# Value products of causal attention with the probabilities as the stationary operand

### What does this kernel compute?

```python
def mla_causal(q, k, v):                       # 8 heads, q and k 96 wide, v 64 wide
    ...
        s = jnp.einsum('bhqd,bhkd->bhqk', qi, kt).astype(jnp.float32) * scale
        ...
        s = jnp.where(mask[None, None], s, -1e30)
        pr = jax.nn.softmax(s, axis=-1).astype(vt.dtype)
        return jnp.einsum('bhqk,bhkd->bhqd', pr, vt)
```

### What was edited?

The value products are turned round. The probabilities, 128 keys by 128 queries, become the loaded operand, and 65 columns move: 64 of values and one of ones. The result has queries on the partitions, for each of the two query blocks 65 columns in the same bank (only the first product into the bank clears it). A full step has eight such products, a half step four. The normalisation then works with one sum per partition: a reciprocal of two columns and a product of two times 64 columns with them, into a new buffer `OS`, which holds the 16 query blocks with the 64 + 64 features of a pair of heads. To get the features back on the partitions, a fourth kind of item, "o", turns two blocks of `OS` on PE (two transposes) and DVE copies them to `mla3`. There are 32 of them, one for each pair of heads and group; each is due two steps after its group's last value product in the odd head, and the list of items is sorted anew to take them in. `ready`, the count of items that scores must wait for, is worked out again from the new places, and POOL's wait for all items becomes a wait for the last projection.

```diff
--- before.py
+++ after.py
@@ -779,7 +779,8 @@
     am = A.bf(8 * 128)
     am3 = am.rearrange("p (i q) -> p i q", i=8)
     PTS = [A.bf(1024) for _ in range(3)]
-    rden = [A.f32(256) for _ in range(2)]
+    OS = A.bf(NOWN * 128).rearrange("p (b d) -> p b d", b=NOWN)
+    rden = A.f32(4)
     kvn = A.f32(2)
     qn = A.f32(3)
     gnw = A.f32(4)
...
@@ -827,9 +829,8 @@
             items.append(("q", 2 * hp + 1, tt))
             ready[(2 * hp + 1, 2 * tt)] = len(items)
             ready[(2 * hp + 1, 2 * tt + 1)] = len(items)
-    NIT = len(items)
     PRO = ready[(0, 1)]
-    done_by = [0] * NIT
+    done_by = [0] * len(items)
     for g in range(2, NG):
         lo, hi = ready[(0, g - 1)], ready[(0, g)]
         t0, t1 = max(0, (g - 1) * g - 4), g * (g + 1) - 4
@@ -842,8 +843,18 @@
             lo, hi = ready[(2 * hp + 1, 7)], ready[(2 * hp + 2, 7)]
             for n, w in enumerate(range(lo, hi)):
                 done_by[w] = PER * (2 * hp + 1) + 66 * n // (hi - lo)
-    for w in range(1, NIT):
+    for w in range(1, len(items)):
         done_by[w] = max(done_by[w], done_by[w - 1])
+    made = [(done_by[w], w, it) for w, it in enumerate(items)]
+    for hp in range(4):
+        for g in range(NG):
+            made.append((min(first_step(2 * hp + 1, g + 1) + 1, NT - 1), len(items), ("o", hp, g)))
+    made.sort(key=lambda m: m[:2])
+    place = {it: w + 1 for w, (t, n, it) in enumerate(made)}
+    ready = {hg: place[items[n - 1]] for hg, n in ready.items()}
+    items = [it for t, n, it in made]
+    done_by = [t for t, n, it in made]
+    NIT = len(items)
 
     def items_at(t):
 
@@ -893,7 +904,7 @@
             ins = e.tensor_scalar(out=w_o3[:, k, :], in0=w_o3[:, k, :], scalar1=gnw[:, k:k + 1], scalar2=None, op0=ALU.mult)
         ins.then_inc(g_wo, 1)
 
-        e.wait_ge(v_it, NIT)
+        e.wait_ge(v_it, ready[(7, 7)])
         for k in range(5, 8):
             e.dma_start(out=wg3[:, k, :], in_=wg_src[:, k, :]).then_inc(d_wg, 16)
         for k in range(4):
@@ -925,6 +936,10 @@
                     t = slice((4 * i + j) * 128, (4 * i + j + 1) * 128)
                     for kc in range(2):
                         ins = e.matmul(ps[:, j * 128:(j + 1) * 128], lhsT=ck3[:, kc, t], rhs=wkv4[:, kc, 1, 128 * h:128 * h + 128], start=(kc == 0), stop=(kc == 1))
+            elif kind == "o":
+                e.wait_ge(v_on, 8 * (2 * h + 1) + i + 1)
+                for b in range(2):
+                    ins = e.transpose(out=ps.bitcast(BF16)[:, b * 128:(b + 1) * 128], in_=OS[:, 2 * i + b, :], identity=ident)
             else:
                 for kc in range(3):
                     ins = e.matmul(ps, lhsT=wq4[:, kc, h, :], rhs=cq3[:, kc, i * 512:(i + 1) * 512], start=(kc == 0), stop=(kc == 2))
@@ -956,8 +971,9 @@
             n = width(t)
             acc = banks[4 + r % 2]
             for j in range(4):
-                ins = e.matmul(acc[0:96, 256 - n:256], lhsT=VS[h % 3][:, 4 * kc + j, :], rhs=PTS[t % 3][:, j * n:(j + 1) * n],
-                               start=(kc == 0 and j == 0), stop=(last(t) and j == 3))
+                for b in range(2 - n // 128, 2):
+                    ins = e.matmul(acc[:, b * 128:b * 128 + 65], lhsT=PTS[t % 3][:, j * n + b * 128 + n - 256:j * n + b * 128 + n - 128],
+                                   rhs=VS[h % 3][:, 4 * kc + j, 0:65], start=(kc == 0 and j == 0 and b == 0), stop=(last(t) and j == 3))
             ins.then_inc(p_pv, 1)
 
         e.wait_ge(v_cs, 4)
@@ -1016,6 +1032,8 @@
                 p4 = ps.rearrange("p (j a d) -> p j a d", j=4, a=2)
                 e.tensor_copy(out=VS[(2 * h) % 3][:, 4 * i:4 * i + 4, 0:64], in_=p4[:, :, 0, :])
                 e.tensor_copy(out=VS[(2 * h + 1) % 3][:, 4 * i:4 * i + 4, 0:64], in_=p4[:, :, 1, :]).then_inc(v_it, 1)
+            elif kind == "o":
+                e.tensor_copy(out=mla3[:, h, i * 256:(i + 1) * 256], in_=ps.bitcast(BF16)[:, 0:256]).then_inc(v_it, 1)
             else:
                 e.tensor_tensor(out=QT3[:, h % 2, c], in0=ps, in1=cs[:, c], op=ALU.mult).then_inc(v_it, 1)
 
@@ -1024,15 +1042,12 @@
             r = 8 * h + g
             a = h % 2
             e.wait_ge(p_pv, t + 1)
-            if r >= 2:
-                e.wait_ge(v_on, r - 1)
-            acc = banks[4 + r % 2]
-            rd = rden[r % 2]
-            cv.mark(e.reciprocal(out=rd[0:32, :], in_=acc[64:96, 0:256]))
+            acc3 = banks[4 + r % 2][:, 0:256].rearrange("p (b d) -> p b d", b=2)
+            rd = rden[:, 2 * (r % 2):2 * (r % 2) + 2]
+            cv.mark(e.reciprocal(out=rd.unsqueeze(2), in_=acc3[:, :, 64:65]))
             cv.settle()
-            cv.mark(e.tensor_copy(out=rd[32:64, :], in_=rd[0:32, :]))
-            cv.settle()
-            e.tensor_tensor(out=mla3[64 * a:64 * a + 64, h // 2, g * 256:(g + 1) * 256], in0=acc[0:64, 0:256], in1=rd[0:64, :], op=ALU.mult).then_inc(v_on, 1)
+            e.tensor_tensor(out=OS[:, 2 * g:2 * g + 2, 64 * a:64 * a + 64], in0=acc3[:, :, 0:64], in1=rd.unsqueeze(2).to_broadcast([128, 2, 64]),
+                            op=ALU.mult).then_inc(v_on, 1)
 
         for w in range(PRO):
             item(w)
```

### Where does the old version spend its time?

One profiled execution on the slowest core, in us unless ns is written; L12 is line 12 of the kernel. 1 busy time (PEld: TensorE's weight loads), 2 busy tenths in 40 slices (PEclk: granted clock), 3 DMA queues, 4 the chain that ended last, 5 costly groups with the idle time before them and its releaser, 6 DMA issues. The chain is left out here.

```text
span 1913.1 us, 34840 instructions; the slowest of 8 cores (1895.4 to 1913.1 us)
## 1 busy us (share of the span) xinstructions
PE 1711.7 (89%) x11872; PEld 1063.5 (56%) x11872; DVE 881.5 (46%) x1716; ACT 986.3 (52%) x1474; POOL 465.0 (24%) x521
## 2 busy tenths in 40 slices
PE   0599999999949999999999999876999999999998
PEld 0255555555527888888888878432444444444433
DVE  0277677677657474275256332385122222121233
ACT  1445545545416888978978889533112122221243
POOL 2366656656440000000000310234001010010134
PEclk9999999999969999999999999876899999999999
DMA  8544444444160000000000736567713031130662
GB/s 210 179 112 111 112 110 112 111 110 111 24 84 2 2 2 2 2 2 2 1 2 2 121 50 104 147 209 169 145 28 133 1 109 51 28 132 1 176 220 111
DMA packets 55161, 159.56 MB, mean 83 GB/s; under 512 B 15408, under 2 KB 17456, under 8 KB 51760
## 3 DMA queue, kind: packets, MB, share of 16 engines
q1 hardware_dynamic: 35440, 116.11, 18.8%
q0 software_dynamic: 19552, 41.23, 13.7%
HBM read 162.37 MB, written 33.55 MB: 102 GB/s over the span
## 5 line engine op out<-in xcount | busy, mean ns | idle before, releaser
L984 ACT ACTIVATE arena<-ps 128x1024 bf16<-128x1024 f32 x576 | 534.5, 975 | 99.5 <-PE ps L945 72.4
L256 PE MATMUL ps<-arena 128*128 128x512 bf16 (+2 forms) x1920 | 378.2, 353 | 86.0 <-DVE arena L570 65.2
L945 PE MATMUL ps<-arena 128*128 128x256 bf16 (+1 forms) x2304 | 354.0, 266 | 13.3 <-ACT arena L984 10.9
L959 PE MATMUL ps<-arena 128*96 128x256 bf16 (+1 forms) x2304 | 335.9, 267 | 0.4 <-DVE arena L1035 0.4
L256 PEld LDWEIGHTS ps<-arena 128*128 128x128 bf16 x1920 | 183.6, 98 | 265.1 <-issue 103.4
L945 PEld LDWEIGHTS ps<-arena 128*128 128x128 bf16 x2304 | 207.8, 97 | 84.8 <-issue 44.2
L959 PEld LDWEIGHTS ps<-arena 128*96 128x96 bf16 x2304 | 248.5, 123 | 7.7 <-issue 1.4
L1031 DVE RECIPROCAL arena<-ps 32x256 f32<-32x256 f32 x64 | 112.2, 1753 | 172.3 <-PE ps L959 171.7
L1393 ACT ACTIVATE arena<-ps 128x512 f32<-128x512 f32 x88 | 52.6, 598 | 247.4 <-PE ps L1322 247.4
L1320 PE MATMUL ps<-arena 128*128 128x512 bf16 x704 | 173.1, 388 | 1.9 <-DVE arena L1463 1.7
L1443 DVE TENSOR_TENSOR arena<-arena,ps 128x512 bf16<-128x512 f32 x88 | 60.6, 689 | 243.4 <-ACT arena L1393 243.4
(11 more groups left out here) (202 smaller groups left out, 2125.2 us busy)
## 6 DMA issues: line engine op xcount, KB each, us to landing
arena<-x_all SPq DMA_DIRECT2D x80, 512.0 KB, 3.9
arena<-x_turned POOLq DMA_DIRECT2D x16, 1024.0 KB, 8.8
hs<-arena SPq DMA_DIRECT2D x28, 512.0 KB, 3.2
arena<-hs SPq DMA_DIRECT2D x28, 512.0 KB, 5.5
arena<-w_in SPq DMA_DIRECT2D x8, 1360.0 KB, 14.2
out<-arena SPq DMA_DIRECT2D x16, 512.0 KB, 2.6
end<-arena SPq DMA_DIRECT2D x12, 512.0 KB, 4.0
arena<-end SPq DMA_DIRECT2D x12, 512.0 KB, 13.8
```

The lines of the kernel that those rows point to most:

```text
L256: ins = e.matmul(bank[:, 0:ncols], lhsT=xt[:, kc, t], rhs=w_in3[:, kc, c0:c0 + ncols], start=(kc == 0), stop=(kc == 7))
L945: ins = e.matmul(ps[:, c0:c0 + n], lhsT=KTS[h % 3][:, blk * 128:(blk + 1) * 128], rhs=QT3[:, h % 2, q], start=True, stop=(kc < 2 * g))
L959: ins = e.matmul(acc[0:96, 256 - n:256], lhsT=VS[h % 3][:, 4 * kc + j, :], rhs=PTS[t % 3][:, j * n:(j + 1) * n], start=(kc == 0 and j == 0 ...
L984: e.activation(out=PTS[t % 3][:, 0:n], in_=pairs[t % 2][:, 0:n], func=AF.Exp).then_inc(a_exp, 1)
```

### What were the times without the change?

| what | us |
|---|---|
| median of 3 runs | 1906.82 |
| lowest, highest run | 1905.29, 2036.31 |
| profiled execution | 1914.7 |
| its span (first to last instruction, slowest core) | 1913.1 |
| the eight cores' spans | 1895.4 to 1913.1 |

### Faster or slower?

New time over old: 0.9786, so faster.

The changed kernel takes 1865.78 us (median of 5 runs, 1862.27 to 2009.21), the kernel before in the same comparison 1906.68. The ratio is 0.9786, 95% interval 0.9772 to 0.9800: faster by 40.9 us, against a forecast of 30.4. The profiled execution took 1865.08 us.

The account below looks back on a forecast made before the run. The exponential-and-scores loop was taken to bound attention steps without items, PE those with them. 22.7 + 4.0 + 2.6 + 2 + 1 - 1.9 = 30.4 us off the 1906.8 median gave 1876 us, range 1855 to 1908.

Parts of the forecast that it names:

- value products, all heads: Attention on PE: cheaper value products save 22.7 us in heads 1, 3, 5, 4.0 in head 0, 2.6 at Q items.
- normalisation inside the stage: DVE in the attention: some 2 us less, 64 times, nearly all hidden; 2 us back near the start, between 0 and 4.
- turned outputs: 32 transpose items on PE: hidden alone in a step, nine sharing with a V item lose 1.9 us; bank costed at nothing.
- end of the stage: Last normalisation to the mix: some 1.9 us given back, some 0.9 added by transposes, copy and hand-offs; 1 us gained.
- The floor and the loop: Attention steps without an item: exponential, scores and hand-offs take 1.92 us per two steps; cheaper value products gain nothing there.
- The pair's price: One weight load plus 65-column value product on PE: 35 ns taken, between bounds of 28 and 55.
- The item cycle: Two attention steps on PE with a projection item between: 2.00 us instead of 2.21, saving 0.21 an item.
- the chain: Loop through an item between two score groups: exponential, hand-offs, scores, values, item, scores, together 3.085 us.
- No gain: Rival: value product pairs on PE keep 55 ns because loads set the pace; 1907 us, no gain or little 0.15.
- the loads in series: Rival: PE's loads run one behind another at 97 ns a pair; 2060 us, slower by this or the clock 0.06.
- the slower clock: Rival: PE's clock falls from 2.4 to 1.2 GHz, adding 0.4 us a loop; part of the slower chance 0.06.
- All items hidden: Rival: free time in attention steps takes up items wholly, odd heads at the floor; 1852 us, gain past 38 us 0.19.

Follow-up runs that it names:

- short_norm: The kernel before with a two-column reciprocal, no copy and a product with constants (outputs left unnormalised); ratio 0.990 to the kernel before, attention stage 620.8 us.
- no_turn: The changed kernel without the transposes and copies that turn the outputs back (result not the reference's); ratio 0.975 to the kernel before, attention stage 593.5 us.
- split_own: The changed kernel with K and V items cut in two, Q in three, and turned outputs in their own accumulator's bank; 1858.12 us, ratio 0.971 to the kernel before.
- long_norm: The changed kernel with the old-length reciprocal and copy put back ahead of the short ones, results unused; ratio 1.012 to the kernel before, attention stage 652.8 us.
- late_weights: The changed kernel with POOL's weight loads held back to the end of the attention; no ratio, runs 1991.63 to 2108.68 us, head 7 at 71.2 to 71.3.

### Why was the prediction right in direction and place, and where it was off?

| term | forecast | measured | by |
|---|---|---|---|
| value products, all heads | 29.3 | 27.3 | short_norm to no_turn |
| normalisation inside the stage | 2 | 13.5 | before to short_norm |
| turned outputs | -1.9 | -1.4 | no_turn to changed |
| end of the stage | 1 | 1.5 | 3.96 to 2.49 |
| sum | 30.4 | 40.9 | medians: 40.9 |

- *The floor and the loop: right.* Two steps without an item stay at 1.92 us, and head 7 gained nothing.
- *The pair's price: the lower bound was the better choice.* Predicted 35 ns of 28 to 55; measured 30. The 7 ns added for loads with less cover were not there.
- *The item cycle: right.* Predicted 2.00, or 1.975 at 28 ns; two cycles in a row took 2.03 and 1.92, 1.975 in the mean. split_own shows that the chain was the cause.
- *The value products' sum: right to 2 us with the short normalisation.* With the long one they give 21.8, 7.5 less than forecast. With the short one their 22.7 for the odd heads came out as 19.8 without turned outputs, the Q items of the even heads as 2.6 for 2.0, head 0 as 5.4 for 4.7 with its Q items.
- *The normalisation: this term failed.* The prediction held that "nearly all were hidden" because DVE was busy 56 of 84 us, and took 2 us at the start. It stood in the way in every odd head: item evictions behind a 1.75 us reciprocal kept PE waiting, 9.3 us in the three by the starts of the items on core 3, and short_norm measured 13.5 in the stage. A busy share cannot show this; it says how much DVE works, not what stands behind a long instruction when PE comes. The prediction had seen the pattern once, in the earlier trace rows, and taken it for a matter of the start.
- *The turned outputs: near in size by two errors that offset each other.* The forecast was 0.63 an odd head (1.9 in three), all of it for steps shared with a V item; measured are 0.45, of which 0.26 is the item bank, which was costed at nothing, so that 0.19 is left for the rest. That they would wait for the normalisation mattered only with a long one (long_norm).
- *Head 7: a miss of 0.9 in the mean*, in the weight traffic, which the prediction costed at nothing; it had said 71 to 72, and it is up to 73.9 by core.
- *The rivals.* No gain fell with the 30 ns; the loads in series fell with the same row, and the slower clock with the 1.00 of the windows, but for a few us on core 1 (below). All items hidden did not come about with this change (odd heads 75.1 over a floor of 71.8, where near 77 was forecast), but nearly did in split_own.

The time lies inside the range, with a gain over 2%, to which the prediction gave 0.19. It got there by a term that none of the rivals named, so that the range held it is luck: its low end was drawn for items hidden in the step's free time.

### What carries over to other kernels?

Before a short task on another engine is called hidden, look in the waits view for what stands behind it in that engine's queue: here one long instruction ahead of an eviction stalled the matrix engine while the other engine was idle a third of the time. Read short stalls from start to start, as the waits listed were 5.9 us of 9.3. A matmul with few moving columns is worth having only where the matrix engine's own work ends the wait; once it no longer does, the next gain is in the order, by cutting what stands in the chain, and each part issued earlier needs its own free buffer first. Undo each part of a change that has two (here the products and the normalisation): their shares were 2 to 1 with the normalisation taken first and near even the other way round, and the sum had next to nothing for it.

### What did the runs show of the hardware?

PE's stream now has eight pairs a step for four, and it stalled where weight transfers run. Core 7 stands between 1107.82 and 1109.75 in order of time:

```profile
1109.75 0.19 PE L975 MATMUL ps<-arena 128*128 128x65 bf16 x1 [1.74 <-issue]
```

A packet of the queue that brings instructions begins at 1107.31 and takes 1.10 us; the DMA view of 1106 to 1111 (packets, MB, share of 16 engines):

```profile
q0 software_dynamic: 161, 0.81, 103.0%
q8 instruction: 1, 0.02, 1.4%
```

On core 1 a stall of 1.92 us at 1116.27 follows such a packet too, begun at 1115.38. Of the stalls of 0.5 us or more at value products in head 7, 17 on the eight cores, each begins 0.5 to 2.1 us after one. But such packets come every 5 to 16 us there, and about as often in late_weights, where no such stall follows. That the transfers make the stalls is shown by late_weights; that the eight pairs have a part in it is likely, as in the kernel before the same traffic (a share of 0.61 in the earlier trace rows) left head 7 at 71.3 to 71.4 on every core. That the transfers do it by holding up the instructions is inferred from these times. The Trainium skill, Runtime: NRT & Kernel Launch, section Instruction fetch mechanics, says that the sequencer fetches blocks of 16 KiB over a DMA queue of its own and that this is mostly hidden. The 0.02 MB of the packet agree, and in heads 0 to 5 no core has such a stall; if the inference holds, it was not hidden at a DMA share of 1.02 (core 7, 1104 to 1112).

The clock can come into it as well. On core 1 it was 1.00 in the stretch that holds this stall, and fell just behind it:

```profile
1116.00:1120.00 4.00, 2.08 (x34) 1.67 (x30) 0.07 (x1) 2.07 (x3) 0.00 (x0) 1.00 0.99 165
1120.00:1124.00 4.00, 3.65 (x39) 3.06 (x40) 0.69 (x3) 3.17 (x4) 0.00 (x0) 0.57 1.05 176
```

So most of 1120 to 1124 was at 1.2 GHz, after PE had stood; from 1124 on it was 1.00 again. Its head 7 took 73.93 us where core 7's, whose clock stayed at 1.00 through a stall of the same length, took 72.94. What decides between the two is open.
